# Retention layer with a ConvFFN on eight cores: context tiles used without their norm, earlier h2 eviction, output stores on another queue

### What is the reference?

```python
def layer(x, pos, pool_buf, ret_state, conv_buf, ...):
    h = rmsnorm(x, g_pre_mix)
    proj = jnp.einsum('bld,dn->bln', h, w_in)
    u_pool, q, k, v, g_ret, g_a, g_r = jnp.split(proj, ...)
    q = rotary(q, pos);  k = rotary(k, pos) * DK ** -0.5
    o, R = retention(q, k, v, ret_state)      # o_n = sum_{m<=n} gamma^(n-m) (q_n.k_m) v_m
    ...                                       # pooling branch, group norm, gates -> m
    x1 = x + rmsnorm(m @ w_out, g_post_mix)
    h2 = rmsnorm(x1, g_pre_ffn)
    up_ext = jnp.concatenate([conv_buf, h2 @ w_up], axis=1)
    c = causal_dwconv(up_ext, conv_w, conv_b)
    val, gate = c[..., :D_FF], c[..., D_FF:]
    f = (gelu(gate) * val) @ w_down
    y = x1 + rmsnorm(f, g_post_ffn)
```

### What does the change do?

Four parts. (1) The seven context tiles are loaded straight as bf16 and are transposed without their norm; ScalarE only sums their squares, and VectorE puts 1/(mean square + eps) into the decay weights of the keys (`weigh`), since the norm enters there twice. Their loads and those of the key weights stand interleaved on GpSimd's queue in order of need; SyncE's queue starts with the tables and loads the first main tiles after the fourth context tile has landed. Two main tiles are transposed during the second key block, the others at other M steps, and each is normalised two tiles ahead. (2) `h2` of the last tile is evicted ahead of the wait for the convolution history, whose load is cut in two small and two large parts. (3) The stores of `y` are issued by ScalarE, the spill has three buffers in place of two, and a residual is loaded once the tile before it in its buffer is summed. (4) The attention steps that remain at the start of the gates come one gate matmul group later.

```diff
-    tail = {1: [("tr", 9)], 2: [("sc", 9), ("ot", 8)], 3: [("o", 9), ("z", 9)], 5: [("ot", 9)]}
+    tail = {2: [("tr", 9)], 3: [("sc", 9), ("ot", 8)], 4: [("o", 9), ("z", 9)], 6: [("ot", 9)]}
...
-TA_AFTER = {1: 0, 2: 1, 4: 2, 5: 3, 7: 4, 8: 5, 10: 6, 11: 7, 13: 8, 14: 9}
+TA_AFTER_K = {4: 0, 6: 1}
+TA_AFTER_M = {1: 2, 3: 3, 5: 4, 7: 5, 9: 6, 11: 7, 13: 8, 14: 9}
...
-        place(A["ur0"], A["scT"], ("GD", 8192), ("fs0", 2048), ("fs1", 2048), ("fs2", 2048), ("junk", 1024),
-              ("fx0", 8192))
-        A["dx0"] = A["scT"]
+        place(A["ur0"], B_F, ("GD", 8192), ("fs0", 2048), ("fs1", 2048), ("fs2", 2048), ("junk", 1024),
+              ("fx0", 8192), ("dx0", 8192), ("fx2", 8192))
...
@@ -404,7 +406,10 @@
             def transpose_x(idx):
                 pb = 4 + 2 * (idx % 2)
                 src = htok[idx] if idx < 7 else xa[idx % 2]
-                w.wait_ge(a_nrm, ("h", idx))
+                if idx < 7:
+                    w.wait_ge(d_ht[idx], "all")
+                else:
+                    w.wait_ge(a_nrm, ("h", idx))
                 claim(*range(2 * pb, 2 * pb + 4))
...
                 k_proj(1, t)
+                if t in TA_AFTER_K:
+                    transpose_x(7 + TA_AFTER_K[t])
...
-                if fc in TA_AFTER:
-                    transpose_x(7 + TA_AFTER[fc])
+                if fc in TA_AFTER_M:
+                    transpose_x(7 + TA_AFTER_M[fc])
...
-                dst = htok[idx] if idx < 7 else xa[idx % 2]
+                dst = xa[idx % 2]
...
             w.wait_ge(d_tab, "all")
-            for idx in range(7):
+            for t in range(7):
+                w.wait_ge(d_ht[t], "all")
+                w.wait_own(a_nrm)
+                e.activation(out=xa[0], in_=htok[t], func=AF.Square, scale=RD,
+                             accum_out=stat[:, 2 * t:2 * t + 1]).then_inc(a_nrm.h, a_nrm.up(("ss", t)))
+            for idx in range(7, 11):
                 norm(idx)
             for fc in range(16):
-                if fc in TA_AFTER:
-                    norm(7 + TA_AFTER[fc])
                 w.wait_ge(p_M, (fc, 0))
                 e.activation(out=Mall[:, 0:2, fc * 256:(fc + 1) * 256],
                              in_=PSf(2 * (fc % 2)).rearrange("p (q n) -> p q n", q=2), func=AF.Copy,
                              scale=gT[:, 0, fc:fc + 1]).then_inc(a_M.h, a_M.up(fc))
+                if fc in TA_AFTER_M and TA_AFTER_M[fc] + 2 < 10:
+                    norm(9 + TA_AFTER_M[fc])
 
...
                         e.activation(out=stat[:, c + 2:c + 3], in_=stat[:, c:c + 1], func=AF.Sqrt, scale=1.0,
                                      bias=EPS).then_inc(a_dn.h, a_dn.up(("sd", t)))
+                        dst = y_s if t == 8 else y_main[t * 128:(t + 1) * 128, :]
+                        for q in range(2):
+                            cs_ = slice(1024 * q, 1024 * (q + 1))
+                            w.wait_ge(v_dn, ("y", t, q))
+                            e.dma_start(out=dst[:, cs_], in_=fx[t % 3][:, cs_]).then_inc(
+                                d_y[t % 3].h, d_y[t % 3].up(t, 16))
 
...
                 e.tensor_tensor(out=t1, in0=t1, in1=t2, op=ALU.add).then_inc(v_rot0.h, v_rot0.up())
                 w.wait_own(v_rot0)
                 e.tensor_tensor(out=kp[t][:, blk * 512:(blk + 1) * 512].rearrange("p (h d) -> p h d", h=4), in0=t1,
-                                in1=bc(dtab[:, t, 4 * blk:4 * blk + 4], 1, 128), op=ALU.mult).then_inc(
+                                in1=bc(dt2[:, t, 4 * blk:4 * blk + 4], 1, 128), op=ALU.mult).then_inc(
...
+            def weigh(t):
+                ms = stat[:, 2 * t + 1:2 * t + 2]
+                w.wait_ge(a_nrm, ("ss", t))
+                e.tensor_scalar(out=ms, in0=stat[:, 2 * t:2 * t + 1], scalar1=EPS, scalar2=None,
+                                op0=ALU.add).then_inc(v_rot0.h, v_rot0.up())
+                w.wait_own(v_rot0)
+                e.reciprocal(out=ms, in_=ms).then_inc(v_rot0.h, v_rot0.up())
+                w.wait_own(v_rot0)
+                e.tensor_scalar(out=dt2[:, t, :], in0=dtab[:, t, :], scalar1=ms, scalar2=None, op0=ALU.mult).then_inc(
+                    v_rot0.h, v_rot0.up())
+
             w.wait_ge(d_tab, "all")
-            root(0)
             evict_x(0)
-            root(1)
             evict_x(1)
             w.wait_ge(d_cs0, "all")
             for t in range(7):
-                if t + 2 <= 6:
-                    root(t + 2)
+                weigh(t)
                 rotary0(0, t)
                 if t + 2 <= 6:
                     evict_x(t + 2)
             for t in range(7):
                 rotary0(1, t)
+                if t in (1, 3, 5):
+                    root(7 + t // 2)
+                if t in TA_AFTER_K:
+                    evict_x(7 + TA_AFTER_K[t])
+            root(10)
             for fc in range(16):
-                if fc in TA_AFTER:
-                    root(7 + TA_AFTER[fc])
                 w.wait_ge(p_M, (fc, 1))
                 e.tensor_scalar(out=Mall[:, 2:4, fc * 256:(fc + 1) * 256],
                                 in0=PSf(2 * (fc % 2) + 1).rearrange("p (q n) -> p q n", q=2),
                                 scalar1=gT[:, 0, fc:fc + 1], scalar2=None, op0=ALU.mult).then_inc(
                     v_M.h, v_M.up(fc))
-                if fc in TA_AFTER:
-                    evict_x(7 + TA_AFTER[fc])
+                if fc in TA_AFTER_M:
+                    evict_x(7 + TA_AFTER_M[fc])
+                    if TA_AFTER_M[fc] + 2 < 10:
+                        root(9 + TA_AFTER_M[fc])
 
...
                                 in1=vv[:, 1024:1184].rearrange("p (s c) -> p s c", s=16)[:, :, 2:10],
                                 op=ALU.mult).then_inc(v_cv.h, v_cv.up(("act", j)))
 
-            w.wait_ge(d_sc, "all")
+            evict_h2(9)
+            w.wait_own(v_b)
+            w.wait_ge(d_sc0, "all")
             for un in range(3):
                 history(un)
-            evict_h2(9)
-            w.wait_own(v_b)
+            w.wait_ge(d_sc, "all")
             for un in range(2 * NJ):
                 conv(un)
                 if un % 2 == 1:
@@ -1176,10 +1208,10 @@
                         k += 1
                         continue
                     k += 1
-                    f, c = fx[t % 2], 80 + 4 * t
-                    if t >= 2:
-                        w.wait_ge(d_y[t % 2], t - 2)
-                    w.wait_ge(d_fx[t % 2], t)
+                    f, c = fx[t % 3], 80 + 4 * t
+                    if t >= 3:
+                        w.wait_ge(d_y[t % 3], t - 3)
+                    w.wait_ge(d_fx[t % 3], t)
                     e.tensor_tensor(out=f[:, 1536:2048], in0=PSf(bank), in1=GD[:, 1536:2048], op=ALU.mult).then_inc(
...
@@ -1233,10 +1265,22 @@
                 e.dma_start(out=WO[:, kc, :], in_=wo_in[kc]).then_inc(d_wo[kc].h, d_wo[kc].up("all", 16))
 
             e.dma_start(out=identb, in_=ident_in).then_inc(d_ident.h, d_ident.up("all", 16))
-            for b in range(2):
-                for h in range(2):
-                    e.dma_start(out=flat(WK[b])[:, h * 4096:(h + 1) * 4096], in_=wk_in[b, h]).then_inc(
-                        d_wk[b][h].h, d_wk[b][h].up("all", 16))
+            def load_wk(b, h):
+                e.dma_start(out=flat(WK[b])[:, h * 4096:(h + 1) * 4096], in_=wk_in[b, h]).then_inc(
+                    d_wk[b][h].h, d_wk[b][h].up("all", 16))
+
+            def load_ht(t):
+                e.dma_start(out=htok[t], in_=xall[t * 128:(t + 1) * 128, :]).then_inc(
+                    d_ht[t].h, d_ht[t].up("all", 16))
+
+            load_ht(0)
+            load_wk(0, 0)
+            load_ht(1)
+            load_wk(0, 1)
+            for t in range(2, 7):
+                load_ht(t)
+            load_wk(1, 0)
+            load_wk(1, 1)
             load_u(0)
             load_qk(0, 0)
             load_qk(0, 1)
@@ -1302,20 +1346,17 @@
 
...
 
         def sync_program(e, w):
             def load_x(idx):
-                src = xall[idx * 128:(idx + 1) * 128, :] if idx < 7 else xsrc(LOOP[idx - 7])
-                if idx >= 3:
+                if idx >= 10:
                     w.wait_ge(a_nrm, ("h", idx - 3))
-                e.dma_start(out=xf[idx % 3], in_=src).then_inc(d_x[idx % 3].h, d_x[idx % 3].up(idx, 16))
-
-            load_x(0)
+                e.dma_start(out=xf[idx % 3], in_=xsrc(LOOP[idx - 7])).then_inc(d_x[idx % 3].h, d_x[idx % 3].up(idx, 16))
+
             e.dma_start(out=tab, in_=tab_in).then_inc(d_tab.h, d_tab.up("all", 16))
-            load_x(1)
-            load_x(2)
             e.dma_start(out=cs0, in_=cs_in[0:7].rearrange("t p c -> p t c")).then_inc(d_cs0.h, d_cs0.up("all", 16))
             e.dma_start(out=cst[:, 0, :], in_=cs_in[16]).then_inc(d_cs.h, d_cs.up(None, 16))
             e.dma_start(out=cst[:, 1:10, :], in_=cs_in[7:16].rearrange("t p c -> p t c")).then_inc(
                 d_cs.h, d_cs.up("all", 16))
-            for idx in range(3, 17):
+            w.wait_ge(d_ht[3], "all")
```

(54 more changed lines are left out.)

### Where does the old version spend its time?

One profiled execution on the slowest core, in us unless ns is written; L12 is line 12 of the kernel. 1 busy time (PEld: TensorE's weight loads), 2 busy tenths in 40 slices (PEclk: granted clock), 3 DMA queues, 4 the chain that ended last, 5 costly groups with the idle time before them and its releaser, 6 DMA issues.

```text
span 2297.2 us, 33926 instructions; the slowest of 8 cores (2288.0 to 2297.2 us)
## 1 busy us (share of the span) xinstructions
PE 2139.4 (93%) x12718; PEld 1207.1 (53%) x12816; DVE 928.6 (40%) x1688; ACT 835.1 (36%) x1646; POOL 102.4 (4%) x197
## 2 busy tenths in 40 slices
PE   1889999999999999999997999999999999999993
PEld 1345656555565555564444555555555555444441
DVE  1654642463345335432444555455455452100023
ACT  2263541343144214512444555555555552100000
POOL 0000000000000100010000000000000001100000
PEclk7999999999999999999998999999999999999996
DMA  9455454537263824386334343343343347916457
GB/s 200 136 149 120 125 91 76 107 103 124 40 137 90 139 42 127 73 140 129 140 136 100 56 74 65 65 74 67 63 74 68 62 74 137 175 41 120 107 180 249
DMA packets 82220, 245.45 MB, mean 107 GB/s; under 512 B 7294, under 2 KB 45306, under 8 KB 67194
## 3 DMA queue, kind: packets, MB, share of 16 engines
q0 software_dynamic: 27792, 130.28, 33.4%
q1 hardware_dynamic: 54268, 113.00, 15.3%
HBM read 327.63 MB, written 46.35 MB: 163 GB/s over the span
## 4 chain that ended last, share of the span: by engine, by line
PE 84%; DMA 6%; ACT 3%; DVE 3%; issue 3%; SPq 1%; DVEq 0%; ACTq 0%
PE ps L661 29%; PE ps L596 15%; PE ps L677 12%; PE ps L639 6%; PE ps L468 6%; PE ps L459 5%; PE ps L477 3%; DMA y_main<-arena 2%; DMA arena<-xall 2%; PE ps L422 2%; ACT arena L704 1%; DMA arena<-sc 1%; DMA arena<-fgd 1%; PE ps L610 1%; PE ps L487 1%
## 5 line engine op out<-in xcount | busy, mean ns | idle before, releaser
L661 PE MATMUL ps<-arena 128*128 128x384 bf16 (+1 forms) x4224 | 690.9, 326 | 16.8 <-DVE arena L1087 16.8
L661 PEld LDWEIGHTS ps<-arena 128*128 128x128 bf16 x4224 | 410.0, 97 | 297.1 <-issue 20.3
L596 PE MATMUL ps<-arena 128*128 128x384 bf16 (+1 forms) x2304 | 380.3, 326 | 0.0
L677 PE MATMUL ps<-arena 128*128 128x512 bf16 x1552 | 340.4, 379 | 2.1 <-DVE arena L1174 0.4
L596 PEld LDWEIGHTS ps<-arena 128*128 128x128 bf16 x2304 | 224.5, 98 | 147.1
L677 PEld LDWEIGHTS ps<-arena 128*128 128x128 bf16 x1584 | 154.9, 98 | 187.4 <-issue 0.8
L1129 DVE SCALAR_TENSOR_TENSOR arena<-arena 128x1184 f32<-128x1184 f32 x88 | 127.7, 1451 | 272.9 <-ACT arena L866 272.8
L793 ACT ACTIVATE arena<-ps 128x386 f32<-128x386 f32 x144 | 70.4, 492 | 275.7 <-PE ps L596 237.2
L468 PE MATMUL ps<-arena 128*128 128x512 bf16 x640 | 149.2, 379 | 0.0
L639 PE MATMUL ps<-arena 128*128 128x512 bf16 (+1 forms) x626 | 138.2, 379 | 1.7 <-DVE arena L1073 0.8
L459 PE MATMUL ps<-arena 128*128 128x512 bf16 x601 | 136.2, 379 | 2.1
(11 more groups left out here) (139 smaller groups left out, 2058.3 us busy)
## 6 DMA issues: line engine op xcount, KB each, us to landing
arena<-wup POOLq DMA_DIRECT2D x44, 1024.0 KB, 8.0
arena<-xall SPq DMA_DIRECT2D x24, 1024.0 KB, 6.2
arena<-wg POOLq DMA_DIRECT2D x48, 512.0 KB, 12.9
arena<-wdn POOLq DMA_DIRECT2D x44, 512.0 KB, 8.8
arena<-sr SPq DMA_DIRECT2D x64, 256.0 KB, 3.5
nr_s<-arena SPq DMA_DIRECT2D x64, 256.0 KB, 2.2
x1d<-arena SPq DMA_DIRECT2D x9, 1024.0 KB, 4.5
arena<-x1d SPq DMA_DIRECT2D x9, 1024.0 KB, 5.7
```

The costliest lines, as they stand in the source:

```text
L596: ins = e.matmul(ps[:, bank * 512:bank * 512 + c1 - c0], lhsT=G[i % 6][:, kc, :], rhs=hT[:, kc, 126 + c0:126 + c1], start=(kc == 0), stop= ...
L661: ins = e.matmul(ps[:, bank * 512:bank * 512 + c1 - c0], lhsT=wb[:, kc, hf * 128:(hf + 1) * 128], rhs=h2T[:, kc, c0:c1], start=(kc == 0), ...
L677: ins = e.matmul(PSf(bank), lhsT=actT[:, kc, 128 * t:128 * t + 128], rhs=DS[down_slot(pc)][:, kc % 4, :], start=(kc == 0), stop=(kc == NJ ...
```

### What were the times without the change?

| what | value |
|---|---|
| time, median of 3 runs | 2399.19 us (2295.42 to 2651.86) |
| the profiled execution's own time | 2298.72 us |
| its span, slowest core (all cores) | 2297.2 us (2288.0 to 2297.2) |
| TensorE busy | 2139.4 us, 93% of the span |
| VectorE, ScalarE busy | 928.6 us, 835.1 us |
| TensorE's longest waits: tile transposes for ScalarE's normalised copy | 68.3 us in 15 waits |
| TensorE's wait in the up projection for the `h2` eviction | 16.8 us in 2 waits |

### Faster or slower?

Faster: a run takes 3.5% less time than it did.

The changed kernel took 2216.86 us in its profiled execution, against 2298.72 us before; the ratio is 0.9654, with a 95% interval of 0.9635 to 0.9673. The forecast was 2216 us. The 2399.19 us given ahead as the median of before included disturbed executions; over five runs it is 2295.8 us.

A forecast was written before the change was run, and what follows sets the result against it. TensorE, busy 93% of the span, was taken as the bound, so only its idle places and the end could pay: 45 + 14 + 22 + 2 = 83 us off 2298.7 us gives 2216 us, range 2194 to 2248 us.

The forecast's parts named there:

- The opening: Kernel start through the M steps: an earlier start (29 us) and shorter M steps (16 us), together 45 us.
- The start of the M steps: In the opening: M steps would start near 92 us instead of 121 us, 29 us earlier.
- two limits of about 60 us: Before the second key block: 12.3 MB at 206 GB/s takes about 60 us; VectorE, some 6 us per tile, sets similar pace.
- The M steps: End of the opening: with norms two tiles ahead they take 57 us instead of 73 us, another 16 us.
- The seam: TensorE's 14.23 us wait for an h2 eviction behind the history load goes; PSUM banks cover the later convolution; 14 us.
- The end: Last stores follow TensorE by 15 to 20 us, some 25 MB still moving there; 22 us gained.
- The attention steps: The later attention steps give perhaps 2 us.
- The rival, that bandwidth holds both edges: Context no sooner, output tiles about 30 us behind TensorE; only seam and part of M steps gain: 2262 us; within 2%: 0.11.

### Why was the prediction right?

The main cause of the 3.5% is the opening. On the median core TensorE is through with the M steps 39 us earlier, 21.9 us by their earlier start and 17.2 us by their shorter length, because it idles less: up to the end of the M steps it idled 74 us on the slowest core before, and 36 us after. With the new opening alone the kernel took 2259.95 us, ratio 0.9837, which is 38 us; the other parts brought the rest, above all an end that comes 20.5 us closer behind TensorE. TensorE's own work is nearly the same, 2139.4 us before and 2137.0 us after.

- The opening, predicted 45 us, measured 39.1 us. The start of the M steps was put at 92 us, from a first key product near 27 us and 6 us of VectorE per tile. Measured: first product at 25.3 to 28.1 us over the cores, VectorE's evictions on the slowest core at 43.1, 49.4 and 55.3 us, so 6.1 us apart, and M steps from 91.3 to 95.0 us. The gain in start was given as 29 us, from core 0 (120.7 us before), and core 0 did gain 28.4 us; but the median core gained 21.9 us, and from the slowest core before to the slowest after it is 25.7 us. The prediction named two limits of about 60 us, bandwidth and VectorE. Up to the first key product it was the loads (24.5 us of waits for two context tiles on the slowest core), from there to the M steps VectorE: TensorE waited 6.4 us for it, 1.4 us for key weights and 0.9 us for a tile.
- What made the earlier start, the prediction did not part. With only the order of the loads changed, norm and float32 kept, M steps started at 104.4 us against 115.2 us before, so that order is worth about half. The other half, to 93.8 us with the whole opening, belongs to the rest of it: tiles used without their norm, that ride as bf16 on the casting queue, between the key weights, behind tables that are loaded first; these were not tried apart. The clock may have a share that no run isolates: with the order alone, two of the seven products of the first block took 5.3 us, begun after waits of 3.3 us at a mean granted clock of 0.62 and 0.66, so mostly at the lower level of 1.2 GHz, while in the changed kernel all but the first took 3.6 us at 1.00, 2.4 GHz. To move only the table that VectorE waited 24 us for made the kernel 0.3% slower.
- The M steps, predicted 16 us: 17.2 us. With each tile normalised in its own step again they took 67.1 us instead of 57.2 us, so 10 us is the norm two tiles ahead; the rest is fewer and wider-spaced transposes.
- The seam, the start of the up projection, predicted 14 us: 15.0 us. TensorE's waits for the `h2` eviction there fell from 16.8 to 2.5 us, and the PSUM banks covered the later convolution as said: from 1181 us on TensorE was busy for 666.0 of 666 us.
- The end, predicted 22 us: 20.5 us. It was to follow TensorE by 15 to 20 us; it follows by 18.6 to 22.7 us (20.1 us on the median core), so at the upper edge. It needs both halves: with two spill buffers in place of three it followed by 32.0 us, with the stores back on the loads' queue by 26.2 us, before by 40.6 us. The bound that was named, the bytes that still move, is near: in a stretch of 40 us shortly before TensorE stops the DMA engines are now 97% busy at 295 GB/s, before 78% at 245 GB/s; behind TensorE they are 82% busy at 285 GB/s. The Trainium skill, page "DMA: Bandwidth & Descriptors", section "Issuing engines are not separate DMA queues", says that issuing DMAs from several engines saves only the time that the sequencer takes to initiate them. Here the second queue saved more than that: to issue two stores took 0.9 to 1.5 us, but behind a load that waited for the store before it to land, the stores came every 11 to 12 us.
- The attention steps, predicted 2 us: 8.1 us. This is the one term that was mis-sized, fourfold. TensorE's waits for the pooling copy fell from 12.0 us to 5.6 us and those for the transposed keys from 2.3 us to 0.9 us, while those of the output transposes for VectorE rose from 4.5 us to 6.4 us; all waits of these stages fell by some 6 us, and the other 2 us are not explained. Only a small part of the first had been counted.

The rival, that bandwidth holds both edges (2262 us), fell: in the first 60 us the engines were as busy as before (96% and 95%), but with what was needed next, and the nine output tiles did not end 30 us behind TensorE.

That the sum was right to 1 us is partly luck, since its errors cancelled: by the median cores the gain in the start was 7 us too large and the attention steps 6 us too small; by the slowest cores the start was 3 us and the end 5 us too large, the attention steps 5.5 us and the seam 2 us too small. The mechanisms of opening, seam and end held.

### What carries over to other kernels?

When the DMA engines are saturated at the start, try the order of need for all the loads, and take the large later loads off the front, before moving any single late transfer: here moving one late table only passed its wait to the tile behind it. An in-order queue that both loads and stores a buffer gains from a second queue and from one more buffer; here each alone gave a part, and both together left the DMA engines nearly full. Size a forecast from the median core as well as the slowest: here the start of one stage was spread from 112.4 to 120.7 us over the cores, and another core was the slowest after the change.

### What did the runs show of the hardware?

A load of short rows crawls beside a stream of long ones. The rotation table (7 x 128 rows of 512 bytes, 448 KB) landed 7.8 us after its issue where it stood second in its queue and was in before the first context tile (14.9 us); 26.9 us behind one float32 tile with half the key weights in flight; and 44.7 us behind one tile with all of them and the pooling weights in flight. In the profile's counts a row of a table is a packet: the first 70 us of the kernel before hold 2176 packets of 512 bytes to 2 KB, as many as its three tables of such rows have rows (896 + 1152 + 128). And the two queues take turns: where the table took 44.7 us, from 15 to 35 us, the casting queue moved 433 packets of some 7 KB and SyncE's queue 433 too, most of them rows of the table; in the four stretches of 5 us in it the counts are 107, 111, 108, 107 and 107, 112, 109, 105. At that pace 896 rows take about 41 us (an estimate from these counts). From 45 to 50 us, with the casting queue at 17 packets, SyncE's moved 1092. The Trainium skill, page "DMA: Bandwidth & Descriptors", section "Queues, rings and completion order", states that each engine takes the queues in turn, one packet at a time; these counts agree.
